# Half of a causal convolution moved to TensorE, squares in halves, and copies of x in eight parts

### What is the reference?

```python
def causal_dwconv(x, w, b):                 # CONV_W = 4
    S = x.shape[1]
    xp = jnp.pad(x, ((0, 0), (CONV_W - 1, 0), (0, 0)))
    y = b
    for k in range(CONV_W):
        y = y + xp[:, k:k + S, :] * w[k]
    return y

def rglru_group(xr, gr, ...):               # 512 channels, 8 heads
    xc = causal_dwconv(xr, conv_w, conv_b)
    r = sigmoid(xc by heads @ w_a + b_a)
    i = sigmoid(xc by heads @ w_x + b_x)
    log_a = -8 * r * softplus(-lam)
    a = exp(log_a)
    bterm = sqrt(-expm1(2 * log_a)) * (i * xc)
    return gelu(gr) * scan(h = a * h + bterm)

# layer: rms_norm(x) @ w_in -> gMLP group (zu, zv) and RG-LRU group (xr, gr)
#        -> two RMS norms -> @ w_out -> norm + residual
#        -> cross-attention to 256 memory tokens -> SwiGLU FFN
```

### What does the change do?

- TensorE convolves channel chunks 0 and 1 (`n_pe` is 2 in every tile): each of the four taps is one f32 matmul with a diagonal 128x128 matrix of that tap's weights, 512 columns, accumulated in PSUM. ScalarE adds the bias when it takes the result out (`conv_ev`). VectorE builds the eight diagonal matrices once. Chunks 2 and 3 stay with `conv0` and `taps`.
- The squares for the RMS, and their statistics matmuls, come in two halves of four chunks, through a buffer of half the size.
- The copies of the core's own x within DRAM come in eight parts of 1 MB, not four of 2 MB, the first after two tiles' scans where it was after four.
- All `busy` matmuls are gone, and steps change place in the programs of TensorE, ScalarE and VectorE.

```diff
-        sq = ar.alloc([KC, NT], BF16)
+        sq = ar.alloc([KC // 2, NT], BF16)
+        diag = ar.alloc([8, 128], F32)
...
             j, i = g1(t), own(t)
+            lun.append(("C", t + 1, 0))
...
-                e.dma_start(out=h1d[:, n * NT:(n + 1) * NT], in_=xsT[:, OWN0 + n * NT:OWN0 + (n + 1) * NT]).then_inc(h1c, 16)
-
-            h1_copy(0, 4)
-            h1_copy(1, 5)
+                e.dma_start(out=h1d[:, n * NM:(n + 1) * NM], in_=xsT[:, OWN0 + n * NM:OWN0 + (n + 1) * NM]).then_inc(h1c, 16)
+
+            for n in range(5):
+                h1_copy(n, n + 2)
             e.wait_ge(l_u, lpos[("K", 3, 0)] + 1)
             e.dma_start(out=wgs, in_=rows(w_in_d[:, 1536:2048])).then_inc(c_wgs, 16)
-            h1_copy(2, 9)
-            h1_copy(3, 10)
+            for n in range(5, NMT):
+                h1_copy(n, n + 3)
...
-            def busy(n):
-
-                e.wait_ge(*held[6])
-                for _ in range(n):
-                    e.matmul(ps[6], lhsT=ones1024, rhs=obig, start=True, stop=True)
+            def conv(t):
+
+                p = unit("C", t, 0)
+                e.wait_ge(l_ev, 2 * t + 1)
+                if t:
+                    e.wait_ge(l_ha, t)
+                else:
+                    e.wait_ge(c_dg, 8)
+                for c in range(n_pe(t)):
+                    for k in range(4):
+                        ins = e.matmul(p[:, c * NT:(c + 1) * NT], lhsT=diag[:, 4 * c + k, :], rhs=xr[:, c, k:k + NT],
+                                       start=(k == 0), stop=(k == 3))
+                ins.then_inc(l_u, 1)
...
                 project(t + 1, 1)
-                if t == -1:
-                    stat(1)
                 if i is not None:
                     o_ystat(i)
+                if j1 is not None:
+                    g_stat(j1)
                 if j3 is not None:
                     if j3 == 0:
                         e.wait_ge(c_id, 1)
                     g_trans(j3)
+                if 0 <= t < NS - 2:
+                    stat(t + 2, 0)
+                conv(t + 1)
...
                 if j1 is not None:
-                    g_stat(j1)
                     g_uv(2 * j1)
-                    g_uv(2 * j1 + 1)
-                if 0 <= t < NS - 2:
-                    stat(t + 2)
                 if j2 is not None:
...
                     g_spatial(j2)
+                if 0 <= t < NS - 2:
+                    stat(t + 2, 1)
+                if j1 is not None:
+                    g_uv(2 * j1 + 1)
...
-                if j2 is None and not gr:
+                if not gr:
                     project(t + 2, 0)
-                if i is None:
-                    busy(16)
-                if gr:
+                else:
                     gate_in(t + 1, 1)
                 gates(t + 1, 0)
-                if j2 is not None and not gr:
-                    project(t + 2, 0)
-                if i is None:
-                    busy(12)
-                else:
+                if i is not None:
...
-                if i is None and kv(t) is None:
-                    busy(12)
...
+            def conv_ev(t):
+
+                if t:
+                    e.wait_ge(l_sg, t)
+                    e.wait_ge(l_xcb, 2 * t)
+                e.wait_ge(l_u, lpos[("C", t, 0)] + 1)
+                for c in range(n_pe(t)):
+                    ins = A(xc[:, c, :], lpair("C", t, 0)[:, c * NT:(c + 1) * NT], AF.Identity, bias=V(80 + c))
+                ins.then_inc(l_ce, 1)
...
+                if j1 is not None:
+                    conv_ev(t + 1)
...
+                if j1 is None:
+                    conv_ev(t + 1)
                 cast(t + 1, 0)
...
+                if i is None:
+                    cast(t + 1, 1)
...
                 tanh(t + 1, 0)
-                cast(t + 1, 1)
                 if i is not None:
+                    cast(t + 1, 1)
                     o_evac(2 * i)
...
-            def square(t):
+            def square(t, q):
...
-                TT(flat(sq), flat(xb[t % 2]), flat(xb[t % 2]), ALU.mult).then_inc(l_sq, 1)
+                x = flat(xb[t % 2][:, 4 * q:4 * q + 4, :])
+                TT(flat(sq), x, x, ALU.mult).then_inc(l_sq, 1)
+
+            def diagonals():
+
+                e.wait_ge(c_id, 1)
+                for c in range(2):
+                    for k in range(4):
+                        TS(diag[:, 4 * c + k, :], ident, V(64 + 4 * k + c), ALU.mult).then_inc(c_dg, 1)
...
                 if 0 <= t < NS - 2:
-                    square(t + 2)
+                    square(t + 2, 0)
...
+                if 0 <= t < NS - 2:
+                    square(t + 2, 1)
```

More of the change, by code:

```diff
@@ L230, in build_program @@
         c_vecs, c_tmask, c_wab, c_ms, c_id = sem("c_vecs"), sem("c_tmask"), sem("c_wab"), sem("c_ms"), sem("c_id")
+        c_dg, l_ce = sem("c_dg"), sem("l_ce")
         c_wx2, c_fu, c_fv = sem("c_wx2"), sem("c_fu"), sem("c_fv")
@@ L291, in kv, with n_pe, n_cv, n_t0 @@
             return {2: 0, 3: 1, 6: 2, 7: 3}.get(t)
+        def n_pe(t):
+            return 2
+        def n_cv(t, h=0):
+            return sum(3 * (4 - n_pe(u)) for u in range(t)) + (3 * (2 - n_pe(t)) if h == 1 else 0)
+        def n_t0(t):
+            return sum(4 - n_pe(u) for u in range(t))
         lun = []
@@ L317, in lfree @@
             return {"R": (l_th, 4 * n + 2 * h + 1), "I": (l_th, 4 * n + 2 * h + 2),
-                    "UV": (g_ge, 2 * n + 2), "K": (k_ev, n + 1),
+                    "UV": (g_ge, 2 * n + 2), "C": (l_ce, n + 1), "K": (k_ev, n + 1),
                     "Y": (o_ev, 2 * n + h + 1)}[kind]
@@ L473, in pool_prog @@
             e.dma_start(out=w_q[:, 0:6, :], in_=rows(w_q_d)[:, 0:6, :]).then_inc(c_wq, 16)
-            e.wait_ge(h1c, 64)
+            e.wait_ge(h1c, 128)
             h1_add(0)
@@ L530, in single, with stat @@
                 held[bank] = (semaphore, value)
[L532 to L535, removed]
-            def busy(n):
-                e.wait_ge(*held[6])
-                for _ in range(n):
-                    e.matmul(ps[6], lhsT=ones1024, rhs=obig, start=True, stop=True)
+            def stat(t, q):
+                e.wait_ge(l_sq, 2 * t + q + 1)
+                if q == 0:
+                    single(6, l_ln, t + 1)
+                for k in range(4):
+                    ins = e.matmul(ps[6], lhsT=ones1024, rhs=sq[:, k, :], start=(q == 0 and k == 0), stop=(q == 1 and k == 3))
+                ins.then_inc(l_st, 1)
+            def conv(t):
[10 more added lines that the diff above has]
+                ins.then_inc(l_u, 1)
             def proj2(p, w_, t, h):
@@ L669, in pe_prog @@
             e.wait_ge(c_ms, 1)
-            stat(0)
+            stat(0, 0)
+            stat(0, 1)
             e.wait_ge(c_wf, 8)
@@ L684, in pe_prog @@
                     g_trans(j3)
+                if 0 <= t < NS - 2:
+                    stat(t + 2, 0)
+                conv(t + 1)
+                if t == -1:
+                    stat(1, 0)
+                    stat(1, 1)
                 if t == 1:
@@ L963, in rstd @@
             def rstd(t):
-                e.wait_ge(l_st, t + 1)
+                e.wait_ge(l_st, 2 * t + 2)
                 if t >= 2:
@@ L989, in conv0 @@
                 e.wait_ge(l_ev, 2 * t + h + 1)
-                for c in (2 * h, 2 * h + 1):
+                for c in range(max(2 * h, n_pe(t)), 2 * h + 2):
                     A(xc[:, c, :], xr[:, c, 3:3 + NT], AF.Identity, scale=V(76 + c), bias=V(80 + c)).then_inc(l_t0, 1)
+            def conv_ev(t):
[6 more added lines that the diff above has]
+                ins.then_inc(l_ce, 1)
             def cast(t, h):
-                e.wait_ge(l_cv, 12 * t + 6 * (h + 1))
+                e.wait_ge(l_cv, n_cv(t + 1 if h else t, 1 - h))
+                if h == 0:
+                    e.wait_ge(l_ce, t + 1)
                 if t:
@@ L1077, in o_ysq @@
                 elif i == 2:
-                    e.wait_ge(l_cv, 12 * NS)
+                    e.wait_ge(l_cv, n_cv(NS))
                 else:
@@ L1106, in o_evac @@
                         else:
-                            e.wait_ge(l_st, NS)
+                            e.wait_ge(l_st, 2 * NS)
                     A(flat(osq[:, 4 * u:4 * u + 4, :]), p, AF.Square).then_inc(o_ev, 1)
@@ L1129, in act_prog @@
             cast_x(1, 1)
-            rstd(1)
             for t in range(-1, NS - 1):
@@ L1146, in act_prog @@
                 conv0(t + 1, 1)
-                if t == -1:
-                    cast_x(2, 0)
-                    cast_x(2, 1)
+                if j1 is not None:
+                    conv_ev(t + 1)
                 if t == 1:
@@ L1164, in act_prog @@
                     g_gelu(2 * j1 + 1)
+                if j1 is None:
+                    conv_ev(t + 1)
                 cast(t + 1, 0)
+                if t == -1:
+                    rstd(1)
+                    cast_x(2, 0)
+                    cast_x(2, 1)
+                if i is None:
+                    cast(t + 1, 1)
                 if j2 is not None:
```

(39 more changed lines are left out.)

### What did one profiled run look like?

The page is one execution under the profiler, slowest core; times in us unless marked ns, Lnnn a source line. Parts: engine busy times, 40 slices in busy tenths (PEclk is TensorE's granted clock), DMA queues, the critical chain, the costliest instruction groups (busy, mean ns, idle before and its releaser), DMA issues.

```text
span 1388.2 us, 22641 instructions; the slowest of 8 cores (1369.2 to 1388.2 us)
## 1 busy us (share of the span) xinstructions
PE 1212.9 (87%) x8697; PEld 840.6 (61%) x8697; DVE 742.6 (53%) x943; ACT 743.9 (54%) x1099; POOL 71.7 (5%) x82
## 2 busy tenths in 40 slices
PE   2878897899999968967779999879999999999995
PEld 0323342344433423535668887668888888888884
DVE  1689894999899767685445656221231313313131
ACT  1667673788777656588647676513242333423322
POOL 1001000000000000001110101100000000000000
PEclk9999998899999989988889999999999999999997
DMA  8375579035764153258785999990101102011000
GB/s 230 120 104 115 72 122 140 12 46 101 112 94 74 15 77 45 33 90 124 130 133 96 165 129 163 128 170 14 62 32 31 62 1 62 2 61 62 1 32 31
DMA packets 89804, 114.31 MB, mean 82 GB/s; under 512 B 2145, under 2 KB 66017, under 8 KB 89698
## 3 DMA queue, kind: packets, MB, share of 16 engines
q0 software_dynamic: 51296, 62.66, 34.3%
q1 hardware_dynamic: 38402, 50.20, 12.9%
HBM read 133.56 MB, written 33.55 MB: 120 GB/s over the span
## 4 chain that ended last, share of the span: by engine, by line
PE 57%; ACT 16%; DVE 9%; DMA 9%; issue 7%; SPq 1%; DVEq 0%; ACTq 0%; POOL 0%; POOLq 0%
ACT mem L950 13%; PE pmem L924 11%; PE pmem L909 10%; PE pmem L906 10%; PE pmem L547 6%; DMA mem<-xsT 5%; PE pmem L541 4%; DMA mem<-w_down 3%; DVE mem L1344 3%; PE pmem L660 3%; DVE mem L1352 2%; PE pmem L510 2%; ACT L950 2%; PE pmem L818 2%; PE pmem L568 2%
## 5 line engine op out<-in xcount | busy, mean ns | idle before, releaser
L950 ACT ACTIVATE mem<-pmem 128x512 f32<-128x512 f32 (+7 forms) x306 | 237.0, 792 | 294.4 <-PE pmem L909 194.2
L1352 DVE SCALAR_TENSOR_TENSOR mem<-mem 128x512 f32<-128x512 f32 (+3 forms) x408 | 290.1, 778 | 134.4 <-ACT mem L950 134.1
L950 ACT ACTIVATE mem<-mem 128x512 f32<-128x512 f32 (+7 forms) x342 | 291.2, 891 | 70.8 <-DVE mem L1352 30.9
L1344 DVE TENSOR_TENSOR mem<-mem 128x1024 f32<-128x1024 f32 (+5 forms) x110 | 168.6, 1565 | 157.0 <-ACT mem L950 127.5
L950 ACT ACTIVATE mem<-pmem,mem 128x256 f32<-128x256 f32 (+1 forms) x288 | 124.3, 506 | 178.7 <-PE pmem L924 117.0
L1344 DVE TENSOR_TENSOR mem<-mem,pmem 128x512 bf16<-128x512 f32 (+1 forms) x96 | 69.6, 731 | 254.0 <-ACT mem L950 245.0
L909 PE MATMUL pmem<-mem 128*128 128x256 bf16 x1408 | 182.5, 273 | 0.0
L906 PE MATMUL pmem<-mem 128*128 128x256 bf16 x1408 | 182.5, 273 | 0.0
L547 PE MATMUL pmem<-mem 128*128 128x512 bf16 x640 | 154.9, 398 | 13.3 <-DVE mem L1344 12.2
L924 PE MATMUL pmem<-mem 128*128 128x256 bf16 x1408 | 158.8, 275 | 7.2 <-DMA mem<-w_down 7.2
L950 ACT ACT_TABLE_LOAD x83 | 106.5, 1283 | 91.1 <-PE pmem L570 45.3
(11 more groups left out here) (81 smaller groups left out, 872.6 us busy)
## 6 DMA issues: line engine op xcount, KB each, us to landing
h1d<-mem POOLq DMA_DIRECT2D x16, 1024.0 KB, 11.5
mem<-h1d SPq DMA_DIRECT2D x16, 1024.0 KB, 7.2
mem<-xsT POOLq DMA_DIRECT2D x13, 1024.0 KB, 16.7
h1d<-xsT SPq DMA_DIRECT2D x4, 2048.0 KB, 18.8
outT<-mem SPq DMA_DIRECT2D x8, 1024.0 KB, 4.1
mem<-xsT SPq DMA_DIRECT2D x6, 1024.0 KB, 20.2
mem<-w_in SPq DMA_DIRECT2D x3, 2048.0 KB, 13.2
mem<-w_gate POOLq DMA_DIRECT2D x8, 704.0 KB, 17.5
```

The lines of the kernel that those rows point to most:

```text
L950: return e.activation(out=out, in_=in_, func=func, **kw)
L1344: return e.tensor_tensor(out=out, in0=a, in1=b, op=op)
L1352: return e.scalar_tensor_tensor(out=out, in0=a, scalar=s, in1=b, op0=op0, op1=op1)
```

### What were the times without the change?

| | before |
|---|---|
| median of the runs | 1396.55 us |
| profiled execution, its time | 1389.7 us |
| its span on the slowest core | 1388.2 us |
| TensorE matmuls busy | 1212.9 us (87%) |
| VectorE busy | 742.6 us (53%) |
| ScalarE busy | 743.9 us (54%) |
| chain that ended last, by engine | PE 57%, ACT 16%, DVE 9%, DMA 9%, issue 7% |

### What was predicted before the run?

No engine alone was taken as the bound: TensorE, VectorE and ScalarE take turns on one chain. 1396.5 - 16 + 5 - 2 - 10 = about 1373 us, with 1343 to 1400 us in 8 of 10 cases.

### What happened to the run time?

New time over old: 1.0237, so slower.

The changed kernel takes 1428.8 us (median of four runs), against 1395.92 us before: a ratio of 1.0237, with a 95% interval of 1.0205 to 1.0269. It is slower, where 1373 us and a small gain had been forecast, and above the range.

The account below looks back on a forecast made before the run.

Parts of the forecast that it names:

- The step that failed: gMLP tiles: matmuls between projection and UV delay statistics and gelu by about what the removed fillers give back; +5 us over eight tiles.
- The price of an f32 matmul: Token-mixer tiles, TensorE: eight added f32 matmuls take at least 1.8 us, estimated 7.2 at four passes, up to 9 allowed.
- VectorE's relief: Early tiles: half of the taps leave the chain between clamp and tanh, about 4 us each in four tiles, 16 us.
- The copies: At the 32.7 us x wait beside two 2 MB copies: smaller copies begun earlier give back some 10 us.
- The own tiles: Own tiles, which had no filler: about -2 us.
- The way to the other side: TensorE without filler, with long f32 matmuls on the chain, lengthens each gMLP tile by 4 us: about 1405 us; no separate chance.

### Why was the prediction wrong?

The main cause of the slowdown is the f32 convolution on TensorE in the eight tiles with gMLP work. With it taken out of these tiles alone, and all else of the change kept, the kernel took 1383.15 us; with it 1428.8; with its matmuls issued twice there 1482.32. So it costs some 45 us net of the relief that it gives VectorE and ScalarE (45.6 by these medians, 45.2 by the ratios 1.0237 and 0.9913), and the rest of the change saves some 12 of the 1395.9 us before (0.9913, with an interval of 0.9872 to 0.9955); together they make the loss of 33 us. Part of the 45 us goes through x, as told below.

- **The step that failed** was that in gMLP tiles the matmuls between projection and UV would be paid by the fillers that go, at +5 us over eight tiles. In the profiled executions these eight tiles took 303.1 us before and 340.1 after, +37.0, more than seven times the term; the span grew by 36.7. Three of them in a row took 107.1 and 121.7 us, 4.9 us more each. The f32 matmuls are 6.87 us of chain: doubling them added 6.83 us per tile. The fillers, some 6 us of a tile, were not 6 us of gain, since they had stood largely in waits: with neither fillers nor convolution the same three tiles took 105.7 us, only 1.4 less than with all the fillers. Where the burst of twelve between the gate halves had been, and the next projection, which now comes earlier, TensorE waits 3.45 us for ScalarE's tanh; a wait of 1.28 us ahead of the convolution took the place of one of 1.33 us ahead of the gates. In the tile from 316 to 358 us TensorE idles 4.7 us (42.2 less 37.5 busy); before it was 1.4 us of 35.2. The page of the kernel before is easily misread here: it puts 4% of the chain, some 55 us, on the line of the fillers.
- **The price of an f32 matmul** was inside its bound: a set of eight took 6.87 us where up to 9 was allowed. The Trainium skill, "FP8 and Floating Point Precision", TensorE Precision Notes, gives true FP32 four passes, and the time in the trace agrees: 6.87 us for eight, against 8 x 0.216 = 1.7 us at the bf16 rate of the same trace (3.45 us for 16).
- **VectorE's relief was booked as time.** Four microseconds less on the chain were expected in each of four early tiles. From the second projection of tile 0 to that of tile 5 the time went from 151.6 us (36.54 to 188.12) to 152.8 (37.68 to 190.44), though VectorE's work from 36 to 190 us fell by 16% (128.1 to 107.4 us). In the two first of these five tiles 3.3 us were gained, and lost later. Two things stand beside the loss, and no run divides it between them: at 160 us VectorE stood 8.5 us waiting for an x transfer, and the granted clock of the stretch fell from 0.94 to 0.82 with the fillers gone (with one burst put back it was 0.93, and the five tiles took 150.4 us). With no convolution on TensorE in any tile the five took 156.6 us, where kernels with it, alike in fillers and copies, took 152.7 to 155.7: the relief was 1 to 4 us, not 16. And the kernel took 1376.7 us, no more than the 1383.15 with the convolution in the early and own tiles. In a gMLP tile the taps were not on the chain either: VectorE idled 9.0 us for TensorE.
- **The copies were judged right in size.** Some 10 us were expected of eight small parts, begun earlier; with the four large ones put back into the changed kernel it took about 13 us more (ratio 1.0329 for 1.0237), and VectorE's waits for x from 190 to 520 us grew from 36.7 to 54.0 us. The gain does not show where it was expected: the tile with the longest wait for x before (32.7 us) took 49.2 us before and after, and 36.7 us once the convolution was out of the gMLP tiles.
- **The own tiles** were put at -2 us. All that follows the eight gMLP tiles took 897.0 us before and 894.4 after, -2.7; that is as forecast, but no more than the runs scatter.
- **Missed altogether**: the second UV, moved to the end of the tile, holds back the transfers queued behind it. The own-x transfer that waits for it was issued 11.9 us after the start of a tile before, 24.5 after, and 17.7 with the convolution out of the gMLP tiles: the order and the convolution both make x late. With the next x tile issued ahead of the one that waits, the kernel took 1419.2 us, 5 to 10 us less (ratio 1.0204 for 1.0237, with intervals that overlap), while the tiles that do not wait for x kept their length.
- **The low clock** is part of the picture and not the main cause. With one burst of twelve fillers put back the gate matmuls went from 0.61 to 0.39 us, and the kernel took 1414.9 us (ratio 1.0167 for 1.0237); but three gMLP tiles still took 120.8 us for 121.7, and what else the burst sped up is not settled. With the convolution out of the gMLP tiles and no filler at all the same gates ran at a clock of 0.50 as well, behind a stop of 3.90 us, and a tile took 35.2 us. These partial gains need not add up with one another.

The way to the other side that the prediction named, TensorE with long f32 matmuls lengthening every gMLP tile by 4 us, is what happened, at 37.0 / 8 = 4.6 us. It had no chance of its own and was priced at about 1405 us, since it left the gains of the early tiles and of the copies standing; a result slower by over 2% had been given 0.09. The profile had the warning: TensorE busy for 33.8 of 35.2 us. To put 6.9 us of work on the engine that is busiest there needs a reason why its fillers are on the chain, and a filler that fills a wait isn't. Not run, and so open, is whether the convolution in bf16, or the same matmuls in the wait between the gate halves, would have paid.

### What carries over to other kernels?

Work moved off an engine is worth what it holds up, and work moved onto another costs its full length if it stands where that engine has no slack: doubling the moved part tells which. Filler work in a busy engine is not room for real work until one has seen what the engine would wait for without it. And a step moved later delays every transfer that is queued behind a wait for it; follow the queues too.

### What did the runs show of the hardware?

An f32 matmul of 128x512 shows as two records, one every 0.43 us at a granted clock of 1.00 (16 in 6.87 us for eight matmuls; the 614 ns that the page gives for one record reach into the next). Its weight load takes 198 ns a record, against 104 for bf16 in the projection; the loads were hidden behind the matmuls here, which were busy for all of the 6.87 us.

TensorE's clock in the gMLP tile of the kernel after, in windows: the first half of the gates, and the second half after the 3.45 us in which TensorE stood still.

```profile
343.60:346.30 2.70, 2.64 (x9) 0.75 (x8) 2.70 (x3) 2.48 (x6) 0.00 (x0) 1.00 1.05 113
349.60:354.00 4.40, 4.31 (x9) 1.01 (x10) 4.00 (x7) 1.88 (x2) 0.00 (x0) 0.50 1.03 167
354.00:358.40 4.40, 4.40 (x18) 1.73 (x16) 3.67 (x4) 1.02 (x1) 0.00 (x0) 0.77 0.05 9
```

It is granted 1.00 (2.4 GHz) before the stop and 0.50 (1.2 GHz) after it, for the whole of the second half; the value matmuls behind get the full clock back part of the way through. That a stretch of 121.7 us hardly gained when a burst kept the clock up in the gates was the surprise: they still started 33.4 us into the tile, behind ScalarE's tanh, and the clock then fell in the value matmuls, to 0.67 for 0.77.
